# Building the mixer's masks on GpSimd during the first feed-forward instead of on VectorE during the second

## The chip, the cores and the metric

The kernel runs on one core of a Trainium2 chip. The metric is the device time of one execution in microseconds (us). It is float32 throughout; each matrix product is made of three float32r products (high by high, high by low and low by high parts), so each weight tile is split on the chip into a high part and a low part before TensorE can use it.

## The reference

Two transformer blocks in a row work on x of shape (1, 256, 1024). The first is a feed-forward, a mixer of three branches (linear recurrence, block attention, attention over a memory) and a second feed-forward. The second has two layers, each of a token mixer and a mixture of 16 experts. What the change touches is used in the token mixer's gated linear recurrence, and in the choice of experts:

```python
def swiglu(x, w_in, w_out):
    a, b = jnp.split(x @ w_in, 2, axis=-1)
    return (jax.nn.silu(a) * b) @ w_out

def step(state, inp):                      # hgrn2_mix, chunks of 64 tokens
    qb, kb, vb, gb = inp
    b = jnp.cumsum(gb, axis=2)
    rel = b[:, :, :, None, :] - b[:, :, None, :, :]
    decay = jnp.exp(jnp.where(causal, rel, -jnp.inf))
    attn = jnp.einsum('bhtd,bhtsd,bhsd->bhts', qb, decay, kb)
    ...
```

The kernel makes `attn` level by level: for L = 1, 2, 4, ..., 64 it computes the products of token pairs whose last common block has 2L tokens, and a 128 x 128 mask of zeros and ones picks those pairs (`level_mask`, seven levels and the diagonal). `chunk_seg` holds, for 4 x 256 positions, 0 at the first token of each chunk of 64 and 1 elsewhere, so that one scan restarts its cumulative sum at each chunk. `rank` is the row 16, 15, ..., 1, by which the first of equal expert scores wins.

## The kernel before

Each engine has its own program; semaphores tie them together. SP streams weight tiles of 1 MB into a ring of six buffers, in a fixed order. For each tile, ScalarE copies it rounded into a high part (`split`, line 665 in the feed-forwards), VectorE subtracts that from the tile into the low part (line 1902), each in two halves of 128 x 1024, and then TensorE uses both.

A feed-forward (`ffn`) has 11 chunks of 256 hidden columns, with a gate, an up and a down tile each. TensorE's order is gate 0, up 0, gate 1, up 1, down 0, gate 2, up 2, down 1, gate 3, and so on: line 1224 has 48 matmuls for each gate or up tile, line 1237 has 24 for each down tile. VectorE's `step` c splits gate c, multiplies chunk c - 1 (line 1909), splits up c, makes the low part of the hidden values of chunk c - 1 (line 1914), and splits down c - 1. The steps up to c = 2 are written out, the others are a loop. Behind the written-out steps a list of extra pieces of work (`between`) is put in, one piece behind each step:

```python
for c in range(1, j0):
    step(0, c)
    if c <= len(between):
        between[c - 1]()
```

In the first feed-forward there is one piece, `memory_rows`, behind step 1: it normalises the 256 memory rows (two sums of squares at line 1809, six small instructions on two numbers a row at lines 1781 and 1785 to 1789, with ScalarE's square root between the first and the second, and two scalings at line 1814). In the second feed-forward there are two: `rope_angles` behind step 1, and `level_masks` behind step 2 (lines 2105 to 2119). The latter is 27 instructions, nearly each with a wait for itself (`link`): the xor of row and column number, three instructions for each level, a copy of the identity for the diagonal, two for `chunk_seg`, one for `rank`. It takes row and column numbers from three iotas that GpSimd makes at the end of the first mixer (lines 543 to 545, behind a wait for the mixer's sum in x).

GpSimd starts with parameter DMAs, the identity (lines 508 and 509), the attention patterns `dist` (lines 515 and 519) and `mla_mask` (line 523 on), and gate weights (line 539). All of this is issued in the first 16 us. Next come the three iotas, and behind them a loop over the two layers of the second block that waits for the layer's mixer (line 549).

Of the kernel before, what the change touches and what calls it, by code (L numbers as in the profile page):

```python
# [17 lines left out]
I32 = mybir.dt.int32  # L18
U8 = mybir.dt.uint8
ALU = mybir.AluOpType  # L20
# [3 lines left out]
P = 128  # L24
SEQ = 256
# [10 lines left out]
HGH, DK = 4, 128  # L36
# [3 lines left out]
NE, NG, EPG, DE = 16, 4, 4, 512  # L40
CHUNK = 64
# [3 lines left out]
LEVELS = [1, 2, 4, 8, 16, 32, 64, 128]  # L45
# [22 lines left out]
def build(nc, a):  # L68

    ctx = ExitStack()  # L70
    with ctx:
# [9 lines left out]
        x = sb("x", [P, T, D])  # L81
# [9 lines left out]
        ident = sb("ident", [P, P])  # L91
# [10 lines left out]
        level_mask = sb("level_mask", [P, 8, P])  # L102
        chunk_seg = sb("chunk_seg", [P, HGH * SEQ], U8)
# [4 lines left out]
        rank = sb("rank", [P, NE])  # L108
# [9 lines left out]
        def view(at, *shape):  # L118
            n = int(np.prod(shape))
            assert at + n <= ARENA, (at, shape)  # L120
            v = arena[:, at:at + n]
            if len(shape) == 2:
                v = v.rearrange("p (a b) -> p a b", b=shape[1])
            if len(shape) == 3:
                v = v.rearrange("p (a b c) -> p a b c", b=shape[1], c=shape[2])
            if len(shape) == 4:
                v = v.rearrange("p (a b c d) -> p a b c d", b=shape[1], c=shape[2], d=shape[3])
            return v
# [20 lines left out]

        prow = view(17408, 2, P)  # L150
        abrow = view(17664, LAYERS, P)
        iot = view(17920, 3, P).bitcast(I32)

        mixT = view(0, KC, SEQ)
        memx = view(19456, T, D)
# [49 lines left out]
        diag = view(19008, KC, P)  # L205
# [37 lines left out]
        two = [b[:, :].rearrange("p (a c) -> p a c", a=2) for b in bank]  # L243
# [123 lines left out]
        s = Signals()  # L367
# [4 lines left out]
        def slot_view(pos, kind):  # L372
# [3 lines left out]
            if kind in (512, 1024):  # L376
# [9 lines left out]
            v=(("xg_lo", KC), ("moe_lo", 6 * NE), ("posT", 2), ("w_slot", NE), ("m_prod", NE), ("m_hid_lo", NE),  # L386
               ("put", NE), ("ye_lo", NE)))
# [105 lines left out]
        def _(pool):  # L493
# [11 lines left out]
            for l in range(LAYERS):  # L505
# [4 lines left out]
                               base=0, pattern=[[-1, P]], channel_multiplier=1).then_inc(s["ident"], 1)  # L510
# [3 lines left out]
            for t in range(T):  # L514
                ins = pool.iota(dist[:, t, :], [[-1, SEQ]], base=t * P, channel_multiplier=1,
                                allow_small_or_imprecise_dtypes=True)
            link(ins)
            for t in range(T):
                ins = pool.affine_select(out=dist[:, t, :], in_=dist[:, t, :], compare_op=ALU.is_ge, fill=-NEG,
                                         base=t * P, pattern=[[-1, SEQ]], channel_multiplier=1)  # L520
# [8 lines left out]
            for n in range(16):  # L529
                ins = pool.memset(rope_t[:, 0, 0, n:n + 1], float(inv[n]))  # L530
# [8 lines left out]
                    pool.dma_start(w, a[name][0].rearrange("(c h) i j -> h i c j", h=2)[half]).then_inc(s["lru_w_in"], 16)  # L539


            pool.wait_ge(s["x"], 4)
            pool.iota(iot[:, 0, :], [[0, P]], base=0, channel_multiplier=1)
            pool.iota(iot[:, 1, :], [[1, P]], base=0, channel_multiplier=0)
            pool.iota(view(0, HGH * SEQ).bitcast(I32), [[1, HGH * SEQ]], base=0, channel_multiplier=0).then_inc(s["patterns"], 1)
            for l in range(LAYERS):

                pool.wait_ge(s["x"], 8 + 4 * l)
# [4 lines left out]
                                   pattern=[[1, P]], channel_multiplier=-1).then_inc(s["slot_patterns"], 1)  # L553
# [1206 lines left out]
        def _(v):  # L1760
            done = [0]

            def link(ins):

                done[0] += 1
                ins.then_inc(s["dve_chain"], 1)
                v.wait_ge(s["dve_chain"], done[0])

            ts, tt, stt, cp = v.tensor_scalar, v.tensor_tensor, v.scalar_tensor_tensor, v.tensor_copy
            M, AD = ALU.mult, ALU.add  # L1770
# [331 lines left out]
                    link(ts(rope_t[:, 8 + n], rope_t[:, 7], -3.1415925, None, ALU.max))  # L2102
                cp(stat[:, 6, 0:1], stat[:, 7, 0:1]).then_inc(s["small_in"], 1)

            def level_masks():

                v.wait_ge(s["patterns"], 2)
                v.wait_ge(s["ident"], 1)
                ts(rank[:, :], iot[:, 1, 0:NE], -1.0, float(NE), M, AD)
                link(tt(iot[:, 2, :], iot[:, 0, :], iot[:, 1, :], ALU.bitwise_xor))  # L2110
                link(tt(diag[:, 0, :], iot[:, 1, :], iot[:, 0, :], ALU.is_gt))
                for n, L in enumerate(LEVELS[:-1]):
                    link(ts(diag[:, 1, :], iot[:, 2, :], float(L), None, ALU.is_ge))
                    link(stt(diag[:, 2, :], iot[:, 2, :], float(2 * L), diag[:, 1, :], ALU.is_lt, M))
                    link(tt(level_mask[:, n, :], diag[:, 2, :], diag[:, 0, :], M))
                link(cp(level_mask[:, 7, :], ident[:, :]))
                idx, low = view(0, HGH * SEQ).bitcast(I32), view(1024, HGH * SEQ).bitcast(I32)
                link(ts(low, idx, CHUNK - 1, None, ALU.bitwise_and))
                link(ts(chunk_seg[:, :], low, 0.0, None, ALU.is_gt))


            link(v.memset(stat[:, :, :], 1.0))
            v.memset(ones[:, :], 1.0)
# [18 lines left out]
            n1 = DFF // FB  # L2142
# [48 lines left out]
            for j in range(4):  # L2191
                for c in range(LC):
                    w = col("convw", 4 * j + c)
                    if j == 0:
                        ins = ts(xb[:, c, :], xl[:, c, 0:SEQ], w, col("convb", c), M, AD)
                    else:
                        ins = stt(xb[:, c, :], xl[:, c, j:j + SEQ], w, xb[:, c, :], M, AD)
# [75 lines left out]
            modulation(0)  # L2273
            ffn_begin("ffn2", n1)
            turn_parts(4, 2, gain("ffn2"))
            ffn("ffn2", n1, n1, (rope_angles, level_masks))
            add_to_x(0.5, lambda: v.wait_ge(tiles_used, place["ffn2"] + 3 * n1))
            v.wait_ge(s["x"], 6)

            scale = DK ** -0.5  # L2280

            for l in range(LAYERS):
                run = l + 1
# [363 lines left out]
```

## Time and profile before

| what | value |
|---|---|
| median of 3 runs | 1794.77 us |
| lowest and highest | 1794.68 and 1797.96 us |
| span of the profiled execution | 1790.9 us |
| TensorE busy | 1656.5 us (92%) |
| VectorE busy | 1229.6 us (69%) |
| ScalarE busy | 1010.2 us (56%) |
| GpSimd busy | 26.9 us (1%) |
| mean granted clock of TensorE | 0.964 |

The span runs from the first to the last instruction of one profiled execution; a time of that execution beyond its span is not recorded, and the median of the three timed runs is 3.9 us above the span. A granted clock of 1.00 is 2.4 GHz and 0.50 is 1.2 GHz. In the rows, PE is TensorE, DVE is VectorE, ACT is ScalarE and POOL is GpSimd; L12 is line 12 of the kernel; `x24` counts instructions.

### The profile page before, as it was taken

The page shows a single profiled execution, that of the slowest core. Times are in us where ns is not written, and L with a number is a line of the kernel's source. Part 1 is how long each engine was busy: PE and PEld are TensorE (multiplying, and loading weights), DVE is VectorE, ACT ScalarE, POOL GpSimd, SP SyncE. Part 2 cuts the span into 40 slices and gives each one's busy share as a digit, 9 for nine tenths or more (in the row PEclk, how much of TensorE's full clock was granted, in tenths as well). Part 3 has the DMA queues.
Part 4 walks back from the last instruction along what each step waited for, and adds up shares of the span by engine and source line. Part 5 has one row for each costly group of instructions (what it writes and reads, how often), then busy time and mean ns, then how long its engine had stood idle before and what let it go on. Part 6 is the DMA issues. An engine that isn't in the chain of part 4 may idle for free.

```text
span 1790.9 us, 27057 instructions
## 1 busy us (share of the span) xinstructions
PE 1656.5 (92%) x10148; PEld 1420.3 (79%) x10148; DVE 1229.6 (69%) x1715; ACT 1010.2 (56%) x1408; POOL 26.9 (1%) x58
## 2 busy tenths in 40 slices
PE   6999998899998989986999999979898879999995
PEld 6999886498997968765788888869697658888884
DVE  5544546565446544776888888865679579888886
ACT  5444445243445433432888888844455268888884
POOL 2000000000000000001000000000000100000000
PEclk9999999999999999996999999989999879999998
DMA  8555589744554569832689989945432338998992
GB/s 269 188 187 187 165 269 343 258 154 154 186 187 141 168 196 351 301 121 68 222 313 332 331 310 334 329 127 168 142 118 95 117 106 318 333 333 308 332 333 83
DMA packets 245834, 401.86 MB, mean 224 GB/s; under 512 B 6522, under 2 KB 151596, under 8 KB 245756
## 3 DMA queue, kind: packets, MB, share of 16 engines
q1 hardware_dynamic: 244792, 398.77, 65.4%
q8 instruction: 55, 0.90, 0.2%
q10 hardware_dynamic: 372, 1.07, 0.2%
q0 software_dynamic: 592, 0.93, 0.2%
q14 instruction: 23, 0.19, 0.0%
HBM read 399.70 MB, written 1.05 MB: 224 GB/s over the span
## 4 chain that ended last, share of the span: by engine, by line
PE 82%; DVE 10%; ACT 4%; issue 2%; DMA 2%; DVEq 0%; ACTq 0%
PE bank L1284 19%; PE bank L1224 14%; PE bank L1308 10%; PE bank L1112 8%; PE bank L1237 6%; PE bank L1100 5%; PE bank L1124 4%; PE bank L1320 3%; PE bank L1151 2%; PE bank L1395 2%; DMA sb_ring<-in_w_in 1%; PE bank L1572 1%; DVE sb_w_lo L1881 1%; DVE sb_w_lo L1947 1%; PE bank L1075 1%
## 5 line engine op out<-in xcount | busy, mean ns | idle before, releaser
L1947 DVE TENSOR_TENSOR sb_w_lo<-sb_ring,sb_moe_hi 128x1024 fp32r<-128x1024 f32 x384 | 448.3, 1219 | 29.6 <-ACT sb_moe_hi L712 29.3
L712 ACT ACTIVATE sb_moe_hi<-sb_ring 128x1024 fp32r<-128x1024 f32 x376 | 373.7, 1058 | 42.1 <-PE bank L1308 33.4
L1902 DVE TENSOR_TENSOR sb_w_lo<-sb_ring,sb_w_hi 128x1024 fp32r<-128x1024 f32 x128 | 151.1, 1222 | 160.1 <-ACT sb_w_hi L665 159.8
L1224 PE MATMUL bank<-sb_hT_hi,sb_w_hi 128*128 128x256 f32 x704 | 201.7, 287 | 6.2 <-DVE sb_w_lo L1902 3.7
L665 ACT ACTIVATE sb_w_hi<-sb_ring 128x1024 fp32r<-128x1024 f32 x128 | 128.4, 1051 | 138.7 <-PE bank L1224 127.5
L1224 PE MATMUL bank<-sb_hT_lo,sb_w_hi 128*128 128x256 f32 x704 | 201.2, 286 | 0.0
L1224 PE MATMUL bank<-sb_hT_hi,sb_w_lo 128*128 128x256 f32 x704 | 201.2, 286 | 0.0
L1284 PE MATMUL bank<-sb_moe_hi,sb_xw_hi 128*128 128x512 f32 x480 | 192.8, 402 | 0.0
L1284 PE MATMUL bank<-sb_w_lo,sb_xw_hi 128*128 128x512 f32 x480 | 190.1, 396 | 0.0
L1284 PE MATMUL bank<-sb_moe_hi,sb_xw_lo 128*128 128x512 f32 x480 | 189.9, 396 | 0.0
L1881 DVE TENSOR_TENSOR sb_w_lo<-sb_ring,sb_proj_hi 128x1024 fp32r<-128x1024 f32 x100 | 117.8, 1220 | 92.1 <-ACT sb_proj_hi L645 91.9
L645 ACT ACTIVATE sb_proj_hi<-sb_ring 128x1024 fp32r<-128x1024 f32 x100 | 100.9, 1061 | 115.8 <-DMA sb_ring<-in_w_in 40.1
L1308 PE MATMUL bank<-sb_moe_hi,sb_hid_hi 128*128 128x512 f32 x512 | 145.4, 396 | 2.9 <-DVE sb_hid_hi L1973 2.9
L1224 PEld LDWEIGHTS bank<-sb_hT_hi,sb_w_hi 128*128 128x128 f32 x704 | 137.3, 195 | 7.8 <-DVE sb_w_lo L1902 4.1
L1224 PEld LDWEIGHTS bank<-sb_hT_lo,sb_w_hi 128*128 128x128 f32 x704 | 137.3, 195 | 0.6
L1224 PEld LDWEIGHTS bank<-sb_hT_hi,sb_w_lo 128*128 128x128 f32 x704 | 137.2, 195 | 0.0
L1112 PE MATMUL bank<-sb_w_lo,sb_hT_hi 128*128 128x256 f32 x480 | 136.4, 284 | 0.0
L1112 PE MATMUL bank<-sb_proj_hi,sb_hT_hi 128*128 128x256 f32 x416 | 120.1, 289 | 0.4 <-DVE sb_w_lo L1881 0.4
L1112 PE MATMUL bank<-sb_proj_hi,sb_hT_lo_l 128*128 128x256 f32 x416 | 118.2, 284 | 0.0
L1308 PEld LDWEIGHTS bank<-sb_moe_hi,sb_hid_hi 128*128 128x128 f32 x512 | 93.7, 188 | 21.5 <-DVE sb_hid_hi L1973 3.4
L1284 PEld LDWEIGHTS bank<-sb_moe_hi,sb_xw_lo 128*128 128x128 f32 x480 | 90.8, 189 | 21.4
L1284 PEld LDWEIGHTS bank<-sb_moe_hi,sb_xw_hi 128*128 128x128 f32 x480 | 90.8, 189 | 20.2 <-issue 0.2
(484 smaller groups left out, 3171.5 us busy)
## 6 DMA issues: line engine op xcount, KB each, us to landing
sb_ring<-in_w_up SPq DMA_DIRECT2D x64, 1024.0 KB, 5.3
sb_ring<-in_w_gate SPq DMA_DIRECT2D x64, 1024.0 KB, 5.3
sb_ring<-in_w_down SPq DMA_DIRECT2D x64, 1024.0 KB, 4.9
sb_ring<-in_ada_w SPq DMA_DIRECT2D x48, 1024.0 KB, 7.6
sb_ring<-in_w_in SPq DMA_DIRECT2D x46, 1024.0 KB, 5.4
sb_ring<-in_ffn_w_in SPq DMA_DIRECT2D x44, 1024.0 KB, 5.1
sb_ring<-in_ffn_w_out SPq DMA_DIRECT2D x22, 1024.0 KB, 5.0
sb_ring<-in_w_out SPq DMA_DIRECT2D x12, 1024.0 KB, 5.4
```

The source lines that it names most:

```text
L645: A(mix_hi(name)[:, c], ring[:, pos % RING, c], ACT.Copy).then_inc(s["mix_hi"], 1)
L665: A(w_hi[:, q % 2, c], ring[:, (pos0 + q) % RING, c], ACT.Copy).then_inc(s["w_hi"], 1)
L712: A(moe_hi[:, q % 3, c], ring[:, at % RING, c], ACT.Copy).then_inc(s["moe_hi"], 1)
L1100: ins = mm(out[:, j * SEQ:(j + 1) * SEQ], w[wp][:, k, j * P:(j + 1) * P], h_parts[hp][:, k, :], start=k == 0 and m == 0 and (turned is Non ...
L1112: ins = mm(out[:, t * FB:(t + 1) * FB], h_parts[hp][:, k, t * P:(t + 1) * P], w[wp][:, k, :], start=k == 0 and m == 0, stop=k == KC - 1 an ...
L1224: ins = mm(bank[4 + 2 * p + b][:, jj * SEQ:(jj + 1) * SEQ], w[wp][:, k, jj * P:(jj + 1) * P], h_parts[hp][:, k, :], start=k == 0 and m == ...
L1237: ins = mm(acc[2 * t + half][:, :], h, w[wp][:, kk, half * 512:(half + 1) * 512], start=start and kk == 0 and m == 0, stop=stop and kk == ...
L1284: ins = mm(out[:, :], x_parts[xp][:, 4 * kh + k, 0:P], w[wp][:, k, :], start=kh == 0 and k == 0 and m == 0, stop=kh == 1 and k == 3 and m ...
L1308: ins = mm(bank[6 + half][:, :], h[hp][:, 2 * kh + kk, :], w[wp][:, kk, half * 512:(half + 1) * 512], start=kh == 0 and kk == 0 and m == 0 ...
L1881: ins = tt(w_lo[:, pos % RING, c], ring[:, pos % RING, c], mix_hi(name)[:, c].bitcast(F32), ALU.subtract)
L1902: ins = tt(w_lo[:, slot, c], ring[:, slot, c], w_hi[:, q % 2, c].bitcast(F32), ALU.subtract)
L1947: ins = tt(w_lo[:, slot, c], ring[:, slot, c], moe_hi[:, q % 3, c].bitcast(F32), ALU.subtract)
```

## The change

`level_masks` goes from VectorE, and with it the three iotas on GpSimd and the scratch tile that they filled. GpSimd builds the same three things itself: it waits for the second silu of the first feed-forward, fills the masks with zeros and the flags with ones, and then cuts each level out of its half of the columns by two affine selects, one for each side of the block (all seven levels of the first side, then all seven of the other). VectorE waits for `patterns` behind the second feed-forward.

```diff
-        iot = view(17920, 3, P).bitcast(I32)
...
-            pool.wait_ge(s["x"], 4)
-            pool.iota(iot[:, 0, :], [[0, P]], base=0, channel_multiplier=1)
-            pool.iota(iot[:, 1, :], [[1, P]], base=0, channel_multiplier=0)
-            pool.iota(view(0, HGH * SEQ).bitcast(I32), [[1, HGH * SEQ]], base=0, channel_multiplier=0).then_inc(s["patterns"], 1)
+            pool.wait_ge(s["silu"], 2)
+            pool.iota(rank[:, :], [[-1, NE]], base=NE, channel_multiplier=0, allow_small_or_imprecise_dtypes=True)
+            pool.memset(level_mask[:, 0:7, :], 0.0)
+            link(pool.memset(chunk_seg[:, :], 1.0))
+            pool.memset(chunk_seg[:, :].rearrange("p (m c) -> p m c", c=CHUNK)[:, :, 0:1], 0.0)
+            upper = []
+            for n, L in enumerate(LEVELS[:-1]):
+                upper.append(level_mask[:, n, :].rearrange("p (m two c) -> p m two c", two=2, c=L)[:, :, 1, :])
+                ins = pool.memset(upper[n], 1.0)
+            link(ins)
+            for n, L in enumerate(LEVELS[:-1]):
+                ins = pool.affine_select(out=upper[n], in_=upper[n], compare_op=ALU.is_ge, fill=0.0,
+                                         base=0, pattern=[[-2 * L, P // (2 * L)], [0, L]], channel_multiplier=1)
+            link(ins)
+            for n, L in enumerate(LEVELS[:-1]):
+                pool.affine_select(out=upper[n], in_=upper[n], compare_op=ALU.is_ge, fill=0.0,
+                                   base=L - 1, pattern=[[2 * L, P // (2 * L)], [0, L]], channel_multiplier=-1)
+            link(pool.memset(level_mask[:, 7, :], 0.0))
+            pool.affine_select(out=level_mask[:, 7, :], in_=level_mask[:, 7, :], compare_op=ALU.not_equal, fill=1.0,
+                               base=0, pattern=[[-1, P]], channel_multiplier=1).then_inc(s["patterns"], 1)
...
-            def level_masks():
-
-                v.wait_ge(s["patterns"], 2)
-                v.wait_ge(s["ident"], 1)
-                ts(rank[:, :], iot[:, 1, 0:NE], -1.0, float(NE), M, AD)
-                link(tt(iot[:, 2, :], iot[:, 0, :], iot[:, 1, :], ALU.bitwise_xor))
-                link(tt(diag[:, 0, :], iot[:, 1, :], iot[:, 0, :], ALU.is_gt))
-                for n, L in enumerate(LEVELS[:-1]):
-                    link(ts(diag[:, 1, :], iot[:, 2, :], float(L), None, ALU.is_ge))
-                    link(stt(diag[:, 2, :], iot[:, 2, :], float(2 * L), diag[:, 1, :], ALU.is_lt, M))
-                    link(tt(level_mask[:, n, :], diag[:, 2, :], diag[:, 0, :], M))
-                link(cp(level_mask[:, 7, :], ident[:, :]))
-                idx, low = view(0, HGH * SEQ).bitcast(I32), view(1024, HGH * SEQ).bitcast(I32)
-                link(ts(low, idx, CHUNK - 1, None, ALU.bitwise_and))
-                link(ts(chunk_seg[:, :], low, 0.0, None, ALU.is_gt))
...
-            ffn("ffn2", n1, n1, (rope_angles, level_masks))
+            ffn("ffn2", n1, n1, (rope_angles,))
...
+            v.wait_ge(s["patterns"], 2)
```

## Rows read from the trace of the kernel before

**Rows 1.** The page: span, and TensorE's busy time, share and instructions.
```profile
span 1790.9 us, 27057 instructions
...
PE 1656.5 (92%) x10148; PEld 1420.3 (79%) x10148; DVE 1229.6 (69%) x1715; ACT 1010.2 (56%) x1408; POOL 26.9 (1%) x58
```

**Rows 2.** Chain that ended last, second feed-forward: start us, us, what.
```profile
359.46 23.38 PE bank L1224 x192
...
388.30 5.77 PE bank L1224 x48
...
408.96 14.30 PE bank L1224 x96
423.26 5.47 PE bank L1237 x24
428.73 11.51 PE bank L1224 x96
```

**Rows 3.** TensorE's waits, 359 to 460: us, times, longest.
```profile
PE bank L1224 <- DVE sb_w_lo L1902: 3.7, 1, 3.7
```

**Rows 4.** Busy time by stretch, second feed-forward, with granted clock (PEclk) behind POOL.
```profile
408.96:414.70 5.74, 5.74 (x27) 5.74 (x28) 3.51 (x4) 2.52 (x3) 0.00 (x0) 0.50 0.12 49
```

**Rows 5.** VectorE's timeline, second feed-forward: start us, us, instruction.
```profile
397.53 0.17 DVE L2109 TENSOR_SCALAR sb_rank<-sb_arena 128x16 f32<-128x16 int32 x1
...
405.63 0.69 DVE L2119 TENSOR_SCALAR sb_chunk_seg<-sb_arena 128x1024 uint8<-128x1024 int32 x1
406.55 2.36 DVE L1902 TENSOR_TENSOR sb_w_lo<-sb_ring,sb_w_hi 128x1024 fp32r<-128x1024 f32 x2 [0.23 <-DVE sb_chunk_seg L2119]
```

**Rows 6.** ScalarE's timeline in both feed-forwards.
```profile
39.48 0.58 ACT L672 ACTIVATE sb_small_a<-bank 128x512 f32<-128x512 f32 x1
...
399.85 2.02 ACT L665 ACTIVATE sb_w_hi<-sb_ring 128x1024 fp32r<-128x1024 f32 x2 [3.21 <-PE bank L1224]
```

**Rows 7.** GpSimd's timeline at the kernel's start.
```profile
6.29 1.09 POOL L509 TENSOR_SCALAR_AFFINE_SELECT sb_ident<-sb_ident 128x128 f32<-128x128 f32 x1 [0.24 <-POOL sb_ident L508]
...
8.90 0.75 POOL L519 TENSOR_SCALAR_AFFINE_SELECT sb_dist<-sb_dist 128x256 f32<-128x256 f32 x2
9.60 0.52 POOL L523 MEMSET sb_mla_mask<- 128x512 f32 x1
...
14.61 1.25 POOL L539 DMA_DIRECT2D sb_arena<-in_lru_x_w  x2
```

**Rows 8.** VectorE's timeline, first feed-forward, around the memory rows.
```profile
43.34 0.17 DVE L1781 TENSOR_SCALAR sb_stat<-sb_stat 128x2 f32<-128x2 f32 x1
...
44.80 1.42 DVE L1814 TENSOR_SCALAR sb_arena<-sb_arena,sb_stat 128x1024 f32<-128x1024 f32 x2
46.13 2.36 DVE L1902 TENSOR_TENSOR sb_w_lo<-sb_ring,sb_w_hi 128x1024 fp32r<-128x1024 f32 x2
```

**Rows 9.** Chain that ended last, first feed-forward.
```profile
18.45 24.78 PE bank L1224 x192
43.22 5.47 PE bank L1237 x24
48.69 11.69 PE bank L1224 x96
```

**Rows 10.** VectorE's timeline at the kernel's start, beside the instructions of rows 7.
```profile
8.92 0.39 DVE L1786 TENSOR_TENSOR sb_stat<-sb_stat 128x2 f32<-128x2 f32 x1
9.34 0.32 DVE L1787 TENSOR_TENSOR sb_stat<-sb_stat 128x2 f32<-128x2 f32 x1
9.70 0.44 DVE L1788 TENSOR_SCALAR sb_stat<-sb_stat 128x2 f32<-128x2 f32 x1
10.18 0.16 DVE L1789 TENSOR_TENSOR sb_stat<-sb_stat 128x2 f32<-128x2 f32 x1
```

**Rows 11.** Busy time by stretch in the first mixer: a stop, and what follows.
```profile
286.90:289.95 3.05, 0.10 (x4) 0.03 (x1) 2.18 (x1) 2.91 (x8) 0.00 (x0) 1.00 1.10 349
289.95:295.38 5.43, 5.42 (x67) 4.30 (x69) 2.29 (x6) 3.44 (x7) 0.00 (x0) 1.00 1.10 349
```

## The prediction, made before the change was run

> **What bounds the kernel now.** I read the page first, for the share of each engine: TensorE is busy 1656.5 of a span of 1790.9 us [rows 1]. So the kernel is a chain of matrix products, and a microsecond is won only where TensorE stands still or runs at its lower clock. Next I read the chain that ended last, in order of time, around the second feed-forward, because that is where VectorE builds the masks. In an undisturbed turn of this loop the gate and up products of a chunk take 11.51 us (96 matmuls) and the down product 5.47 us. The chain shows the gate and up products of chunks 0 and 1 together (192 matmuls), down of chunk 0, gate of chunk 2 from 388.30, and next, past up of chunk 2 and down of chunk 1, the 96 matmuls of chunk 3, which begin only at 408.96 and take 14.30 us [rows 2]. Undisturbed, the pair that begins at 388.30 would end at 399.81, down of chunk 1 at 405.28, and the next pair would run from 405.28 to 416.79. It really ends at 423.26. The stage is 6.47 us late.
>
> The waits say what it waited for: TensorE stood 3.7 us in this loop, once, for VectorE's low parts of a weight tile [rows 3]. The rest of the 6.47 is the clock: in the first 5.74 us after that stop the granted clock is 0.50, the 1.2 GHz level, and 14.30 - 11.51 = 2.79 us are lost by it [rows 2, 4]. So 3.68 + 2.79 = 6.47.
>
> VectorE's own order of work shows why it was late. Behind the split of a down tile it worked through the masks from 397.53 to 405.63 + 0.69 = 406.32, and only then split the next gate tile (406.55 to 408.91); TensorE started 0.05 us later [rows 5]. The 27 mask instructions are one chain with a wait behind nearly each of them, so they cost 8.8 us of VectorE's time with no room for the splits.
>
> **The change, part by part.** *Masks leave VectorE.* The next split of a gate tile needs ScalarE's high part first, whose two halves stand at 399.85 and end 2.02 us later [rows 6]. Without the masks VectorE would take them up there and be done about one half's time, 1.2 us, behind ScalarE: 399.85 + 2.02 + 1.2 = 403.1. TensorE wants it at 405.28, so 2.2 us to spare. Nothing else becomes late in place of the mask: this is how every later turn of the same loop runs. The whole 6.47 us comes out: -6.47. The stages behind it hang on the same chain through TensorE, so I let the end move by the full amount.
>
> *Three iotas leave GpSimd* at the end of attention. Nobody waits for them except the masks: 0.
>
> *VectorE gets a wait on the masks* ahead of layer 0. GpSimd will have been done since the first feed-forward; a wait that is met already costs no more than the 0.05 us from one engine to the next above: 0. Behind it the whole of VectorE's layer 0 is queued, so it would be dear if GpSimd were late, but it cannot be by these times.
>
> *GpSimd gets about 27 instructions behind a wait for the second silu.* GpSimd's own queue: its DMAs are all issued by 14.61 + 1.25 us [rows 7], and the next thing it does after the new work waits for layer 0's mixer to add to x, hundreds of us later. Nothing is queued behind it that anyone misses, and SP waits for none of it. For GpSimd alone the work is free.
>
> It is not free for VectorE. The second silu ends at 39.48 + 0.58 = 40.06 [rows 6]. From there I lay out GpSimd's time. Fills and iota: the 512-wide fill took 0.52 us, 1.0 ns an element [rows 7]; 896 + 1024 + 7 x 64 + 144 elements make 2.6 us, to about 42.7. Then 14 affine selects of 64 elements and one of 128. The trace has two of 256 elements in 0.75 us, 0.38 each [rows 7]; by elements ours would take 0.09, and 0.38 is the bound above. So 15 take between 1.5 and 5.7 us, and they lie somewhere between 42.7 and 49.
>
> Exactly there VectorE runs the memory rows, which the first feed-forward's chunk 2 waits for: small statistics from 43.34, two scalings, and the split of gate tile 2 that ends at 46.13 + 2.36 = 48.49 [rows 8]. TensorE ends down of chunk 0 at 43.22 + 5.47 = 48.69 and starts the next pair there [rows 9]. With 0.05 us from VectorE to TensorE [rows 2, 5] the margin is 48.69 - 48.54 = 0.15 us. This is the tightest place of the loop: whatever VectorE loses between 43.3 and 48.5, beyond 0.15 us, TensorE loses.
>
> Does VectorE lose anything beside GpSimd? At the start of the kernel the same two-element statistics run beside GpSimd's affine selects and a fill. They took 0.39, 0.32 and 0.44 us, where the next one, behind that fill, took 0.16; and they end at 9.31, 9.66 and 10.14, where GpSimd's selects end at about 9.28 and 9.65 and its fill at 10.12 [rows 7, 10]. So a VectorE instruction that starts during one of GpSimd's is held until that one ends: 0.23, 0.16 and 0.28 us each, 0.22 in the mean.
>
> The Trainium skill, "SBUF — State Buffer", section "Who interferes with whom", says the same more strictly: the shared port pair goes whole to whichever instruction came first, and the other blocks fully, but a VectorE instruction with two SBUF inputs is held only by a GpSimd instruction that reads. The trace agrees for the selects (0.39 and 0.32 us); what the fill held was a one-input scaling (0.44 us) [rows 10]. By that rule the fills would hold nothing in the two-input sums of squares ahead of 43.34, and the bound below would be 2.65 in place of 3.2.
>
> Ten VectorE instructions lie on the way from 43.34 to 48.49: six statistics, two scalings, two halves of the split; ahead of them two sums of squares run beside the fills. Lower bound: none is held, 0. Upper bound: all twelve by the longest hold seen, 12 x 0.28 = 3.36. Our selects have a quarter of the elements of those seen, so for the ten I take about half of the mean hold, 0.12, and nothing for the two: 10 x 0.12 = 1.2, less the margin of 0.15, gives +1.05 us on TensorE (bounds 0 and 3.2). Does the clock fall after such a stop? After a stop of 3.0 us at 286.9 the granted clock was 1.00 in the stretch that followed [rows 11]; after 3.68 it was 0.50 [rows 4]. So up to 3.0 I add none, and keep 2.79 for the upper end.
>
> **Sum.** -6.47 + 1.05 = -5.4 us: the span goes from 1790.9 to 1785.5. The profiled execution has 3.9 us less in its span than the median of the runs, 1794.77; I keep what lies around the span and predict 1794.77 - 5.4 = 1789.4.
>
> **Rivals.** *All hidden.* The selects are so short (0.09 us), or GpSimd so late or early, that VectorE is held under 0.15 us in all: 1794.77 - 6.47 = 1788.3. Against it stands that VectorE was held three times in a row at the start. *The stall moves to the first feed-forward.* VectorE loses all of GpSimd's selects: 15 x 0.38 = 5.7, less 0.15, and the stop is now over 3.7 us, so the clock falls too, 2.79: -6.47 + 5.55 + 2.79 = +1.9, or 1796.7. It breaks even at a stop of 6.47 - 2.79 = 3.7 us. The Trainium skill, "Perfetto Trace Analysis", section "Optimizing Scalar/DVE Operations", warns of just this: moving work between these two engines might not help, because they share a port. For this rival stand three holds out of three, and the place with the least margin. Against it: ten VectorE instructions would have to be held 0.38 each and more besides, over the longest seen, while GpSimd itself stands behind VectorE's two scalings. *Slower.* One mechanism: selects over a view of many short runs (64 runs of one element for the first level) cost far more than over one run. The longest select of the trace took 1.09 us [rows 7]; ten holds of that are 10.9, less 0.15, plus 2.79: -6.47 + 13.5 = +7.1, or 1801.9. It passes the old time at 0.38 us a hold and 0.2% above it at 0.74. The shorter rows of the same instruction speak against it: that long one ran beside VectorE's long two-input pass. *The change doesn't do what it says*, that is, VectorE is late at 405 for another reason, I give nothing: the chain has no other work in that stretch.
>
> **Chances and range.** Partly held, as summed: 0.62. All hidden: 0.14. Stall moved: 0.18. Slower by long selects: 0.06. A measurement of this kernel tells about 0.2%, 3.6 us, from no change. So faster is 0.76, same 0.18, slower 0.06. Low end: all hidden, and a slow stretch elsewhere that comes out shorter. How much that is, the first 192 matmuls of the two feed-forwards show, 24.78 and 23.38 us, 1.4 apart [rows 2, 9]: 1788.3 - 1.4 = 1786.9. High end: held by the bound and the clock falls all the same: 1794.77 - 6.47 + 3.2 + 2.79 = 1794.3. That leaves out the slower case and most of the moved stall.
>
> **What would show it.** In the trace after: no wait of TensorE for low parts near 405 and a clock of 1.00 through that pair; GpSimd busy from about 40.1 to 48; VectorE's statistics behind 43.3 longer than 0.17 us; the pair of chunk 2 of the first feed-forward starting at 49.7 instead of 48.69. I am wrong if that pair starts later than 52, if the clock falls there, or if the selects take over 0.4 us each.

## The result: 0.46% faster, and a little faster than the range allowed

| | before | after |
|---|---|---|
| median of 5 runs | 1794.77 us | 1787.92 us |
| lowest and highest | 1794.62 and 1797.96 us | 1783.36 and 1790.17 us |
| profiled execution: time, span | not recorded, 1790.9 us | 1790.17, 1788.2 us |
| its mean granted clock | 0.964 | 0.964 |

The ratio is 0.9954 (95% interval 0.9942 to 0.9966), 8.3 us of gain, so the changed kernel is faster, as forecast; the two medians alone differ by 6.9 us. On the old median of 1794.77 the ratio makes 1786.5 us. The forecast was 1789.4, and the low end of its range, 1786.9, lies 0.4 us above what was measured, though inside the interval (1784.4 to 1788.7 us). The changed kernel's profiled execution is the slowest of its five, so its span flatters the old kernel.

The page of the changed kernel, span and engines, to be read against [rows 1]:

```profile
span 1788.2 us, 27055 instructions
...
PE 1656.1 (93%) x10148; PEld 1419.9 (79%) x10148; DVE 1223.2 (68%) x1688; ACT 1010.6 (57%) x1408; POOL 35.7 (2%) x82
```

VectorE has 27 instructions and 6.4 us less, GpSimd 24 instructions and 8.8 us more.

**The second feed-forward.** The chain that ended last in the changed kernel, from the pair of chunk 2 on (start us, us, what), against [rows 2]:

```profile
390.80 11.51 PE bank L1239 x96
402.31 5.47 PE bank L1252 x24
407.78 11.51 PE bank L1239 x96
419.29 5.47 PE bank L1252 x24
424.76 11.51 PE bank L1239 x96
```

Pairs of gate and up products and down products now follow each other without a gap. From the start of chunk 2's pair to the start of the second pair behind it went 428.73 - 388.30 = 40.43 us [rows 2]; here it is 424.76 - 390.80 = 33.96. That is 6.47 us less, the forecast term to the hundredth. TensorE has no wait in this loop any more, and the clock stays up. Busy time by stretch over the pair that was slow before (stretch, its length, busy time of TensorE, its weight loads, VectorE, ScalarE and GpSimd, granted clock, DMA share, GB/s), against [rows 4]:

```profile
407.78:419.29 11.51, 11.51 (x98) 11.51 (x97) 5.33 (x5) 4.50 (x5) 0.00 (x0) 1.00 0.54 184
```

**The first feed-forward.** The price is paid here, and it shows in one line, TensorE's waits of the changed kernel between 40 and 60 us (us in total, times, longest):

```profile
PE bank L1239 <- DVE sb_w_lo L1917: 0.9, 1, 0.9
```

GpSimd's timeline in the changed kernel (start us, us, instruction, idle time before and what ended it):

```profile
39.86 0.14 POOL L542 IOTA sb_rank<- 128x16 f32 x1 [24.14 <-ACT sb_small_a L687]
39.94 0.85 POOL L543 MEMSET sb_level_mask<- 128x896 f32 x1
40.73 0.95 POOL L544 MEMSET sb_chunk_seg<- 128x1024 uint8 x1
...
41.78 0.67 POOL L549 MEMSET sb_level_mask<- 128x64 f32 x7
42.53 2.62 POOL L552 TENSOR_SCALAR_AFFINE_SELECT sb_level_mask<-sb_level_mask 128x64 f32<-128x64 f32 x7
45.22 4.72 POOL L556 TENSOR_SCALAR_AFFINE_SELECT sb_level_mask<-sb_level_mask 128x64 f32<-128x64 f32 x7
...
50.24 0.29 POOL L559 TENSOR_SCALAR_AFFINE_SELECT sb_level_mask<-sb_level_mask 128x128 f32<-128x128 f32 x1
```

The first of the seven selects of line 552, by itself:

```profile
42.53 1.02 POOL L552 TENSOR_SCALAR_AFFINE_SELECT sb_level_mask<-sb_level_mask 128x64 f32<-128x64 f32 x1
```

And VectorE's in the same stretch, against [rows 8]:

```profile
40.67 1.22 DVE L1824 CUSTOM_DVE_ANT_0 sb_arena<-sb_arena 128x1024 f32<-128x1024 f32 x1
...
41.82 1.22 DVE L1824 CUSTOM_DVE_ANT_0 sb_arena<-sb_arena 128x1024 f32<-128x1024 f32 x1
43.08 0.50 DVE L1796 TENSOR_SCALAR sb_stat<-sb_stat 128x2 f32<-128x2 f32 x1
43.87 0.17 DVE L1800 RECIPROCAL sb_stat<-sb_stat 128x2 f32<-128x2 f32 x1 [0.30 <-ACT sb_stat L602]
44.07 0.16 DVE L1801 TENSOR_TENSOR sb_stat<-sb_stat 128x2 f32<-128x2 f32 x1
44.27 0.23 DVE L1802 TENSOR_TENSOR sb_stat<-sb_stat 128x2 f32<-128x2 f32 x1
44.54 0.25 DVE L1803 TENSOR_SCALAR sb_stat<-sb_stat 128x2 f32<-128x2 f32 x1
44.82 0.16 DVE L1804 TENSOR_TENSOR sb_stat<-sb_stat 128x2 f32<-128x2 f32 x1
45.02 1.82 DVE L1829 TENSOR_SCALAR sb_arena<-sb_arena,sb_stat 128x1024 f32<-128x1024 f32 x2
46.76 2.43 DVE L1917 TENSOR_TENSOR sb_w_lo<-sb_ring,sb_w_hi 128x1024 fp32r<-128x1024 f32 x2
```

Lay the two beside each other. GpSimd's selects begin at 42.53. VectorE's first statistic starts at 43.08, during the first select, which ends at 43.55; it takes 0.50 us where it took 0.17 alone, to 43.58, two more take 0.23 and 0.25 in place of 0.16 to 0.17, the two scalings 1.82 in place of 1.42, the split 2.43 in place of 2.36. These holds add up to 0.33 + 0.07 + 0.08 + 0.40 + 0.07 = 0.95 us. Less the margin of 0.15 us that would be 0.80; TensorE also starts 0.14 us behind the end of the split (49.19 to 49.33), where the forecast put 0.05, which makes the 0.9. The holding is mutual: the first seven selects take 2.62 us (0.37 each in the mean), the second seven, beside scalings and split, 4.72 (0.67 each). The two sums of squares, the first of them wholly beside the fills, take 1.22 us each, as long as in the kernel before, where GpSimd did nothing:

```profile
42.08 1.22 DVE L1809 CUSTOM_DVE_ANT_0 sb_arena<-sb_arena 128x1024 f32<-128x1024 f32 x1
```

That agrees with the Trainium skill, "SBUF — State Buffer", section "Who interferes with whom", by which a fill of GpSimd, which reads nothing, doesn't hold a VectorE instruction with two SBUF inputs.

So the two direct terms are -6.47 and +0.90, together -5.57 us, against a forecast of -5.4. The rest of the gain is not in either feed-forward. The experiments ask whether the 0.90 is really GpSimd's, whether it can be had back, and where the rest comes from.

### The profile page after: what moved, and what is told of

It is laid out like the page before. It is cut to its first block, busy times and chain, and to the rows that moved or that the text cites. A ratio compares the mean times of both kernels' runs of the same rounds, so it can differ in the third digit from the quotient of the medians.

```text
span 1788.2 us, 27055 instructions
## 1 busy us (share of the span) xinstructions
PE 1656.1 (93%) x10148; PEld 1419.9 (79%) x10148; DVE 1223.2 (68%) x1688; ACT 1010.6 (57%) x1408; POOL 35.7 (2%) x82
## 3 DMA queue, kind: packets, MB, share of 16 engines
HBM read 399.70 MB, written 1.05 MB: 224 GB/s over the span
## 4 chain that ended last, share of the span: by engine, by line
PE 82%; DVE 10%; ACT 4%; issue 2%; DMA 1%; ACTq 0%; DVEq 0%
PE bank L1299 19%; PE bank L1239 14%; PE bank L1323 10%; PE bank L1127 7%; PE bank L1252 6%; PE bank L1115 5%; PE bank L1139 4%; PE bank L1335 3%; PE bank L1166 2%; PE bank L1410 2%; DMA sb_ring<-in_w_in 1%; DVE sb_w_lo L1896 1%; DVE sb_w_lo L1962 1%; PE bank L1587 1%; PE bank L1090 1%
```

## The experiments

Every kernel ran beside the kernel before on the same chip. Times of one kernel scatter by several us from run to run, the changed kernel's from 1783.26 to 1796.31, so beside the ratios I use means over all runs: the kernel before 1794.2 us (81 runs, standard deviation 2.8), put together from four batches with means between 1793.5 and 1795.6. A +- gives a 95% interval. The "direct" shift is what a kernel's own profile shows in the two feed-forwards, against [rows 2, 9].

**1. The changed kernel again, twice.** No edit.

> The changed kernel once more, for how its time scatters. Theory (clock): what the change does for certain is -6.47 us in the second feed-forward and +0.7 us in the first, -5.8 us in all or 0.9968; the rest of the 0.9954 measured first comes from where the stretches of low clock fall behind later stops, which differs from one execution to the next. So the two local numbers repeat within 0.1 us, the granted clock falls at partly other stops than in the first profile, single runs scatter over 4 us or more, and the ratio lies nearer to 0.9968 than 0.9954, between 0.9950 and 0.9975. Rival (a constant further gain of 2.4 us, from a place not yet found): 0.9954 again within 0.0005, runs within 2 us, and a stretch of the profile that is shorter in both profiles of the changed kernel for no reason of the clock.

> The changed kernel a third time, for the size of what is left over. So far the mean of its 17 runs is 1786.9 us and that of 53 runs of the kernel before 1794.3, -7.4, of which -5.8 are seen directly. Theory (clock scatter with no fixed sign): the mean of the new runs against the runs before beside them lies between -4 and -8, and the mean of all comes nearer to -5.8; the mean granted clock is again above that of before by 0.003 to 0.004, about half of which the stretch of low clock at 405 accounts for. Rival (a steady further gain from the clock at later stops): -7 to -9 again.

Measured: 0.9955 (0.9941 to 0.9969), median 1785.34, and 0.9962 (0.9947 to 0.9977), median 1786.62, 12 runs each. Over all 29 runs of the changed kernel the mean is 1786.8 us, 7.3 +- 1.3 below the kernel before. Both profiles show the same wait of 0.9 us in the first feed-forward and none in the second. So the gain is no accident of five runs, though its size is partly one: 7.3 in place of 8.3. The gain is 1.8 us more than the 5.57 of the two feed-forwards; the interval (6.0 to 8.7) leaves that sum out, if only by 0.4. Neither expectation is decided: the ratio didn't come nearer to 0.9968, as the first put it, and the single runs lie up to 13 us apart, against its rival; the third set is 6.8 us below the runs beside it, inside the theory's -4 to -8 and just short of the rival's -7.

The granted clock gives a hint what kind of time the 1.8 us are. Its mean over a whole execution is 0.9634 in 76 runs of the kernel before and 0.9669 in the 29 of the changed one. The 5.74 us at 0.50 that went from the second feed-forward [rows 4] make 5.74 x 0.5 / 1790.9 = 0.0016 of this 0.0035. So 0.0019 of it was gained somewhere else. Among the 76 runs of the kernel before, which are of one kernel on two chips, the time falls by 1.06 us per 0.001 of clock (correlation -0.89), so 0.0019 stand for an estimated 2.0 us. That is the size of what is missing.

**2. The build of the masks after the memory rows.** GpSimd waits for the fourth silu, 34 us later, where VectorE's next work isn't urgent.

```
-            pool.wait_ge(s["silu"], 2)
+            pool.wait_ge(s["silu"], 4)
```

> GpSimd builds behind the fourth silu, not the second, so beside turns of the loop where VectorE has about 2 us to spare in each split. Theory: VectorE is held as before, but TensorE never waits for it; the pair of chunk 2 of the first feed-forward starts at 48.6 to 48.7 as in the kernel before, and all pairs of the loop take 11.51 us. For certain -6.47 us, 0.7 less than the change as made; ratio 0.9964, with the clock's scatter between 0.9946 and 0.9972. Rival (the hold costs TensorE wherever it falls): a wait of 0.5 us or more for low parts in the loop behind chunk 3, ratio as the change as made.

> GpSimd's masks behind the fourth silu, a second time, beside the changed kernel on the same chip. Theory: 0.7 to 0.9 us less than the changed kernel, from the hold in the first feed-forward that is not there; that is less than the scatter of the runs (standard deviation 2 to 4 us), so the interval will not tell the two apart, but the profile will: 48.6 against 49.4 for the start of the pair of chunk 2. Rival (later stops fall otherwise and outweigh it): more than 2 us on either side of the changed kernel.

GpSimd's selects in this kernel:

```profile
76.77 4.20 POOL L552 TENSOR_SCALAR_AFFINE_SELECT sb_level_mask<-sb_level_mask 128x64 f32<-128x64 f32 x7
81.04 2.26 POOL L556 TENSOR_SCALAR_AFFINE_SELECT sb_level_mask<-sb_level_mask 128x64 f32<-128x64 f32 x7
```

Those of line 556 by themselves (shortest, median and longest in ns), and the first of them:

```profile
L556 POOL TENSOR_SCALAR_AFFINE_SELECT sb_level_mask<-sb_level_mask x7: 256/312/662, 81.0 to 83.0; 128x64 f32<-128x64 f32 x7
81.04 0.66 POOL L556 TENSOR_SCALAR_AFFINE_SELECT sb_level_mask<-sb_level_mask 128x64 f32<-128x64 f32 x1
```

VectorE does one short multiplication beside the first of these seven and nothing beside the others, and they still differ: each writes 64 elements, but the first, whose view has 64 runs of one element, takes 0.66 us, and the last, with one run of 64, takes 0.26. The first of line 552, beside an idle VectorE, takes 0.66 us too. In the changed kernel that first select took 1.02 us, beside the sum of squares and the first statistic.

Its chain in the first feed-forward, against [rows 9]:

```profile
43.14 5.47 PE bank L1252 x24
48.60 11.68 PE bank L1239 x96
```

The pair of chunk 2 begins at the end of the down product again, and TensorE has no wait between 40 and 200 us. So the 0.90 us belong to the place of GpSimd's work. The time doesn't show it: 0.9951 (0.9937 to 0.9965) in 5 runs and 0.9966 (0.9952 to 0.9979) in 12, a mean of 1787.0 us over the 17, which is 0.2 +- 1.5 above the changed kernel where 0.9 below was to be expected. It is no better version that can be told apart.

**3. GpSimd's work alone.** The kernel before, with the new block on GpSimd added behind the second silu, and VectorE's masks left where they were.

```
+            pool.wait_ge(s["silu"], 2)
+            pool.iota(rank[:, :], [[-1, NE]], base=NE, channel_multiplier=0, allow_small_or_imprecise_dtypes=True)
...
             pool.wait_ge(s["x"], 4)
```

> The kernel before, masks by VectorE and all, and GpSimd's new work behind the second silu besides (into the same tiles, which VectorE writes again later). Theory: the first feed-forward is 0.7 us later from chunk 2 on, and the stop of 3.7 us in the second with its low clock stays: +0.7 us, ratio 1.0004, with the clock's scatter between 0.9985 and 1.0020. Rival (a further gain or loss of 2 us or more comes with the work on GpSimd, not with its going from VectorE): ratio under 0.9985 or over 1.0015, and another stretch that moves in the profile.

Its waits of TensorE from 40 to 60 us, and its chain in the second feed-forward:

```profile
PE bank L1244 <- DVE sb_w_lo L1922: 0.9, 1, 0.9
```

```profile
411.08 14.31 PE bank L1244 x96
```

The wait is there without the rest of the change, as is the slow pair of [rows 2]. Measured: 1.001 (0.9999 to 1.0021), the mean 1.5 +- 1.1 us above the kernel before. That is the 0.90, with little beside it. In this one profile the pair starts 2.12 us later than in [rows 2]; the rest of that lies ahead of the wait, where the first 144 products of the loop take anything from 17.56 to 20.17 us in the six profiles with the early build: 20.17 here, an estimated 19.0 in the kernel before (24.78 less 5.77 for 48 products [rows 2, 9]). No fall of the clock follows the stop: the pair of chunk 2 takes 11.75 us in the changed kernel, at clock 1.00, and 11.69 before [rows 9].

**4. The stop filled, the masks left on VectorE.** The kernel before, with 14 spare products on TensorE in the second feed-forward, behind the down product of chunk 1, where it stood still for 3.68 us. Their results are used nowhere.

```
+                if name == "ffn2":
+                    pe.wait_ge(s["hidden"], base + j0 - 1)
+                    for m in range(14):
+                        mm(bank[6][:, :], hT_hi[:, m % KC, 0:P], hT_hi[:, 0:2, :].rearrange("p a b -> p (a b)"), start=True, stop=True)
```

> The kernel before, with 14 spare products (128x128 by 128x512) on TensorE in the stop of 3.7 us in the second feed-forward, into a bank that the next pair overwrites; nothing reads them. Theory: the masks still delay the split, so the pair of chunk 3 still starts at about 408.96, but with the clock at 1.00 it takes 11.5 us and not 14.3: -2.8 us, ratio 0.9984, with the clock's scatter between 0.9965 and 1.0003. Rival (the low clock there isn't due to the stop): the pair takes 14.3 us all the same, ratio 1.0000.

Its stretches, the spare products and the pair behind them (columns as above):

```profile
405.30:409.14 3.84, 3.33 (x15) 2.44 (x14) 3.58 (x5) 0.00 (x0) 0.00 (x0) 1.00 0.58 194
409.14:420.91 11.77, 11.77 (x97) 11.77 (x98) 5.87 (x6) 5.02 (x6) 0.00 (x0) 1.00 0.34 116
```

TensorE still begins this pair at 409.14, late as before (408.96 in [rows 2]), but now it was at work until shortly before, and the pair takes 11.77 us at clock 1.00 in place of 14.30. So 2.53 of the 2.79 us came with the stop, by the clock, and not from VectorE or the DMA. Direct shift: -2.5 us. Measured: 0.9958 (0.9944 to 0.9972), mean 6.4 +- 1.7 us below. This kernel does the masks the old way, stands still or spins as long as the old one, and yet gains nearly all that the change gains. So some 4 us of its gain lie beyond the pair: the expectation was right for the pair and missed the time (0.9984 expected, with 0.9965 as its low end).

**5. The later work moved back in time.** The changed kernel, with 8 or 15 of the same spare products at the same place, so that all work behind the second feed-forward runs 1.8 or 3.4 us later while TensorE never stands still there.

```
+                    for m in range(8):
```

> The changed kernel with 8 spare products on TensorE (nothing reads them) behind down of chunk 1 in the second feed-forward, so that all that follows is 1.8 us later, with no stop and no low clock there. Theory (place): whether the clock falls at a later stop depends on where that stop lies in time, and the change moved the stop in front of the query up-projection of layer 0 out of the low clock (24 products of that line took 11.0 us in both profiles with the stop at 405 and 8.0 us in all four without it). A delay of 1.8 us moves it back in: 24 products take 10 to 11 us, and the time is 1.8 + 2 to 3 = about 4 to 5 us above the changed kernel, ratio 0.9975 to 0.9985. Rival (the extra gain is a steady one of the change itself): 8.0 us, and 1.8 us in all, ratio 0.9965.

> The same with 15 spare products, 3.4 us. Theory (place): this delay puts the later stops back where they lie in the changed kernel as far as the clock goes, so the 24 products of the query up-projection take 8.0 us, and the kernel loses the 3.4 us alone: ratio 0.9974, less than or equal to the time with the shorter delay. Rival (the extra gain is a steady one): 8.0 us too, ratio 0.9974, but then 1.6 us above the kernel with the shorter delay. Second rival (any delay undoes it): 11.0 us here too.

The chain of the kernel with 15; the last row is the query up-projection of which both expectations speak:

```profile
405.90 3.40 PE bank L1266 x15
409.30 11.51 PE bank L1239 x96
...
634.92 8.01 PE bank L1591 x24
```

| kernel | direct shift | mean against before | beyond the direct shift |
|---|---|---|---|
| changed, masks on GpSimd | -5.57 | -7.3 +- 1.3 (29 runs) | -1.8 |
| fourth silu | -6.47 | -7.1 +- 1.1 (17) | -0.7 |
| changed + 8 products | -3.75 | -3.6 +- 1.6 (12) | +0.2 |
| changed + 15 products | -2.16 | -5.2 +- 1.7 (12) | -3.1 |
| before + 14 products | -2.53 | -6.4 +- 1.7 (5) | -3.8 |
| before + GpSimd's block | +0.90 | +1.5 +- 1.1 (12) | +0.6 |

The ratios of the two are 0.998 (0.9969 to 0.9992) and 0.9974 (0.9961 to 0.9987), and their 24 products took 9.70 and 8.01 us, much as the theory had it. A fixed gain behind the feed-forward would have made the kernel with 15 products 1.6 us slower than the one with 8; its mean is 1.6 us lower, which is 3.2 +- 2.1 from that. So the gain there isn't a fixed sum that goes with the masks. The two kernels whose later work is moved by nearly the same time (-2.2 and -2.5) have nearly the same extra gain (-3.1 and -3.8), though one builds the masks on GpSimd and the other on VectorE. That the extra goes with how far the later work is moved is not shown by two such values, with intervals of 1.7 us.

**6. One later place.** In the mixer of the second block's layer 0 the query up-projection, 24 products of line 1572, runs right after a wait of 2.0 us for ScalarE. The chain of the kernel before, and its stretch there:

```profile
637.37 11.00 PE bank L1572 x24
```

```profile
637.37:648.37 11.00, 11.00 (x25) 6.29 (x26) 1.02 (x2) 0.00 (x0) 0.00 (x0) 0.72 0.29 88
```

The same 24 in the changed kernel (L1587 there), and in the kernel with 8 spare products:

```profile
633.42 8.01 PE bank L1587 x24
```

```profile
633.90 9.70 PE bank L1591 x24
```

The same work takes 11.00, 9.70 or 8.01 us by the clock alone. It takes 11.00 in the kernel before and in experiment 3, which have the stop at 405, and 8.01 in all three profiles of the changed kernel. Does this place carry the extra? To see, TensorE was kept busy in the lull ahead of it, in the kernel before (in layer 0) and in the one with the fourth silu (in both layers).

```
-                pe.wait_ge(s["cT_out"], 2 * l + 1)
                 pe.wait_ge(s["h_act"], 3 * l + 3)
                 pe.wait_ge(s["h_dve"], 3 * l + 3)
+                if l == 0:
+                    for m in range(8):
+                        mm(bank[7][:, :], hT_hi[:, m % KC, 0:P], hT_hi[:, 0:2, :].rearrange("p a b -> p (a b)"), start=True, stop=True)
+                pe.wait_ge(s["cT_out"], 2 * l + 1)
```

> The kernel before, stop at 405 and all, with 8 spare products in the stop of 2.0 us in front of the query up-projection of layer 0. Theory (place): the clock stays up there, the 24 products take 8.0 and not 11.0 us, and the stage behind is 3.0 us earlier; by the profiles 1 to 2 us of that are given back at the next stop that falls (near 757): ratio 0.9984 to 0.9994. Rival (the low clock there isn't due to the stop in front): 11.0 us, ratio 1.0000.

> The best version so far: GpSimd's masks behind the fourth silu, and 8 spare products in front of the query up-projection of both layers. Theory: as with the fourth silu (0.9951), and the clock no longer falls at that line in either layer, which it did not there in layer 0 either, but did in layer 1 (9.7 us in both profiles so far read): up to 1.7 us less, ratio 0.9942 to 0.9951, and a smaller scatter. Rival (the low clock comes at the next stop instead): 0.9951.

The chain of the first of them, with the slow pair of the second feed-forward still there:

```profile
409.15 14.35 PE bank L1224 x96
...
637.62 8.01 PE bank L1575 x24
```

The filler did its work, 3.0 us less in these 24 products, and the time didn't change: 0.9999 (0.9984 to 1.0013), mean 0.1 +- 2.1 us above, where 1 to 3 us less were expected. In this profile the 3.0 us are still there at the end (span 1787.8), but it is of the third fastest of the twelve executions (1789.62, with a mean of 1794.2), so it doesn't show what the others did. In the other kernel, 0.9967 (0.9952 to 0.9982), mean 6.1 +- 2.2 below, no better than without the filler, and against the 0.9942 to 0.9951 expected. There the rival is seen: in layer 1 the 24 products took 8.01 us in place of 9.70, but the clock fell behind the next stop, one of 2.4 us for ScalarE, in the 16 products behind it:

```profile
1273.96:1277.45 3.49, 3.49 (x17) 3.48 (x18) 2.57 (x3) 3.49 (x5) 0.00 (x0) 0.55 0.63 221
```

The next 48 products begin 0.52 us before those of the fourth-silu kernel, of a lead of 1.7:

```profile
1278.52 5.76 PE bank L1127 x48
```

```profile
1279.04 6.01 PE bank L1127 x48
```

So this place by itself isn't seen to set the end. How gains come and go can be followed in the times at which the same product starts in different kernels, against the kernel before (us; the time at the left is that of the kernel before, and lies up to 0.3 us from the start of a piece of the chain, as it is that of a single product):

```
start in before    after  changed again  changed third  before+block  before+14
388.25              2.50           1.07           2.14          2.11       0.18
428.68             -3.97          -5.40          -4.33          2.13      -2.35
648.63             -6.94          -8.37          -7.31          2.15      -5.32
878.36             -4.49          -7.32          -6.39          2.03      -2.04
1286.63            -4.58          -9.27          -8.36          1.94      -3.10
1765.74            -2.71          -9.16          -8.21          2.04      -3.20
```

Between 388 and 429 us every kernel without masks on VectorE gains 6.47. Up to 649 us each of them gains 3.0 more, at the 24 products above. Then they part: one profile of the changed kernel gives back 4.2 us up to the end, two of the same kernel gain 0.8 or 0.9 more, and the kernel with 14 products gives back 2.1. The first profile lost 1.6 us more already ahead of 388, at the stop near 290 us [rows 11]. All these executions stand still there for the same 3.0 us, but what follows has another clock. The stretch behind it in the first profile, against [rows 11]:

```profile
290.66:294.00 3.34, 3.34 (x20) 3.01 (x24) 0.00 (x0) 0.00 (x0) 0.00 (x0) 0.55 1.10 350
```

Before, the clock was 1.00 there [rows 11], and in the two other profiles of the changed kernel it didn't fall either.

The kernel with the fourth silu was profiled twice, and rules one reading out. Behind the same stop, 2.96 us long in both, the same 16 products, in the first profile and in the second:

```profile
289.88:291.82 1.94, 1.94 (x20) 1.77 (x24) 0.00 (x0) 0.00 (x0) 0.00 (x0) 1.00 1.10 349
```

```profile
289.89:293.54 3.65, 3.65 (x20) 3.32 (x24) 0.00 (x0) 0.00 (x0) 0.00 (x0) 0.50 1.10 350
```

One kernel, one stop, starts 0.01 us apart, and the clock is 1.00 once and 0.50 once. So where a stop lies, counted from the kernel's start, doesn't decide by itself whether the clock falls behind it; it differs between executions of one program. That speaks against the theory of experiments 5 and 6 as it was put.

## Why the prediction was right and wrong

**The masks' stop: right, to the hundredth.** -6.47 us, of which 3.68 were the stop and 2.79 the clock behind it. Experiment 4 shows the split: with the stop filled by other work 2.53 of the 2.79 go and the 3.68 stay.

**Nothing else becomes late in its place: right.** TensorE has no wait in that loop.

**Iotas and the new wait of VectorE at nothing: right as far as seen.** GpSimd is done at 50.5 us, long before VectorE comes to the wait.

**GpSimd's build holds VectorE in the first feed-forward: right mechanism, size off by a little.** Forecast was 1.2 us of holds and +1.05 us on TensorE. Measured were 0.95 and +0.90; the wait of 0.9 is in all six profiles with the early build and in neither of the late one. The size of one hold was spread as it was not in the forecast: not 0.12 for each of ten, but 0.33 at the first statistic, 0.40 on the scalings and 0.07 or 0.08 on three more. So not every VectorE instruction that starts during one of GpSimd's is held, as the forecast read it from the kernel's start: three statistics took 0.16 or 0.17 us, as alone, though selects follow each other without a gap there.

**GpSimd's own time: wrong.** It was done at 50.5, not at about 48, and the selects took 7.34 / 14 = 0.52 us each, over the 0.4 at which the text calls itself wrong. The forecast went by their number of elements, and that isn't what sets their time: undisturbed they took from 0.66 us, with 64 runs of one element, to 0.26, with one run of 64 (experiment 2), where those of [rows 7], with four times the elements, took 0.38. The second seven were held by VectorE, which the forecast named as a point against a rival and left out of its own sum. It cost nothing, since nobody waits for GpSimd there.

**No fall of the clock after a stop of up to 3.0 us: right in the first feed-forward**, where the stop was 0.90. As a rule it doesn't hold: behind the stop of 3.0 us near 290 us the clock was 0.55 in one profile of the changed kernel, 0.50 in one of the fourth-silu kernel, and 1.00 in others.

**The step that failed: that all behind the two feed-forwards moves by the full amount and is otherwise as it was.** The forecast let the end move "by the full amount", which puts the clock at the later stops at nothing, and it widened the low end by a single slow stretch of 1.4 us. Its direct terms were nearly right, -5.57 against -5.4. But what lies behind the feed-forwards didn't just move, its clock changed: the mean of the 29 runs lies 1.8 us beyond the direct terms, and the first five runs 2.7; one place alone changes by 3.0 us between profiles, and the two kernels with direct shifts of -2.2 and -2.5 came out at -5.2 and -6.4. Had the low end been widened by what a single place can show, 3.0 us, in place of 1.4, it would have been 1788.3 - 3.0 = 1785.3, and the 1786.5 above it. That the measured time fell just outside the range, and not just inside, is chance: over 29 runs the gain is 7.3 us, and the low end allowed 7.9.

Two smaller points belong here. The hold was put 0.15 us too high. And the 3.9 us taken as lying around the span are too much: in the later runs of the kernel before a time is 1.7 to 1.9 us above its span, so the profiled execution must have taken an estimated 1790.9 + 1.8 = 1792.7 us, 2 us under the median. The difference of -5.4 doesn't change by that, but it was a first sign, before the change was run, of how far executions of one kernel lie apart.

**The rivals.** "All hidden" was the nearest in time and wrong as a mechanism: the hold was there. "The stall moves" fell on its size, 0.90 against the 3.7 us at which it would break even. The Trainium skill's warning, "Perfetto Trace Analysis", section "Optimizing Scalar/DVE Operations", came true only in part: the two engines did hold each other, but VectorE lost 0.95 us, where the stop and its low clock had cost 6.47. "Long selects" had a true mechanism and the wrong size. A view of many short runs does cost more than one run, 0.66 us against 0.26 (experiment 2), and the select with 64 runs is the one that held the first statistic for 0.33 us; but the holds were 0.10 us in the mean of ten, against the 0.38 at which it would break even.

**What stays open.** Which of the later stops carry the extra, and how much of it is the change's own and how much the scatter of the runs. The filler at one of them, in two kernels, changed the profile there and not the time. Why the clock falls behind one stop and not behind an equal one isn't shown by any run here; the place of the stop in the kernel's time is not the whole of it, by the two profiles of the fourth-silu kernel.

## What to carry to other kernels

A stop of the engine that bounds the kernel costs its length and what the clock takes behind it, here 3.68 and 2.79 us, and both can be read in the chain and in the windows; to clear its cause away returned both. Work on an engine that has time to spare isn't free when its instructions hold those of one that has none: lay it out against the tightest margin of the other, row by row, and price a select by the runs of its view as well as by its elements. The clock behind later stops differs between executions of one kernel, so a range of the forecast needs the scatter of the kernel's own runs as a floor, and one profile of a kernel is one draw of it.

## What was not expected of the hardware

One kernel on one chip ran from 1783.26 to 1796.31 us, and three profiles of it differ by 6.4 us in their spans (1788.2, 1781.8, 1782.7); the mean granted clock was 0.964, 0.969 and 0.970, at the stop near 290 us the clock is 0.55 in the first and 1.00 in the others, and the 24 products of layer 1's query up-projection take 9.70 us in the first and 8.01 in the others. The Trainium skill, "TensorE: Matmul & The Clock Gate", section "What's actually happening", says that the number of products at the lower clock varies between runs of one kernel. The runs here agree, with 1.94 and 3.65 us for the same 16 products in two executions, and the range should have been built on that scatter. A GpSimd select of 64 elements on 128 partitions took between 0.26 and 0.66 us undisturbed, by how many runs its view is cut into, and up to 1.23 beside a split of VectorE's.
